# Storing the last tile's output from ScalarE's DMA queue, and issuing the modulation slabs without waiting for the constants

## The chip, the cores and the metric

The kernel runs as one program on the 8 cores of one Trainium2 chip. Each core has its own inputs and never talks to another one. The metric is device time in microseconds (us) of the slowest core. A core has five engines with an instruction stream each: TensorE (PE; its weight loads are shown apart as PEld), VectorE (DVE), ScalarE (ACT), GpSimd (POOL) and SyncE (SP). They meet only at semaphores. SP, ACT and POOL can issue DMAs. Here SP's DMAs run in the queue that the profile calls hardware_dynamic, POOL's in software_dynamic, and all of them share 16 DMA engines. ACT issues none in the kernel before.

## The reference, cut to what matters

One layer of a streaming encoder trunk is computed for two request groups with shared weights: four prompts of 8192 tokens and eight samples of 32 tokens, model width 1024.

```
shift1, scale1, gate1, shift2, scale2, gate2 = Linear(SiLU(c))     # per sequence, 1024 -> 6 x 1024
h  = RMSNorm(x) * (1 + scale1) + shift1
z  = h @ w_in                       # mLSTM q,k,v,o,i,f and sliding-window q,k,v
x  = x + gate1 * (concat(mLSTM(z), SWA(z)) @ w_out)
h2 = RMSNorm(x) * (1 + scale2) + shift2
x  = x + gate2 * (relu(h2 @ w_up)^2 @ w_down)        # x is the output y
```

The keys, values and recurrent states of both groups are outputs too.

## The kernel before

**Work of a core.** A core owns half a prompt (4096 tokens) as 8 main tiles of 512 tokens (`u` = 0 to 7), and one sample. Before the main tiles it runs a prefix pass over 8 tiles of 512 tokens (`xp`), which only builds the recurrent state. The residual of a main tile lives in `xr[u % 2]`, as 8 column blocks (`c` = 0 to 7) of 128 x 512 f32. The instruction order of each engine is written out by hand, one function for each engine; engines run ahead of each other as far as the semaphores allow.

**The head.** SP loads the constants (`cst`, one DMA, semaphore `ld_c`), then the first two prefix tiles `xp` (2 MB each) and some small states. POOL waits for `ld_c` (L1502), then issues the first four modulation slabs of `w_ada` (16 DMAs of 128 x 1024, cast to bf16, into `fs` and `h2T`; `load_wa`, L1500), and behind them the weights `w_k` and `w_v` (L1505, L1506). PE's `mod(j)` (L250) multiplies slab `j` with SiLU(c); VectorE adds the bias (`modT`), forms the scales `gam`, and ScalarE's `pre_pass` scales the first prefix tile (`sb_uT`, L629), on which all later matmuls stand. SiLU(c) needs the constants, the slabs don't. VectorE opens with a few memsets; the copy into `GA[:, 8:12]` waits for the memsets of `BM` and `GA` through the semaphore `d_gz`. Its helper `split` (three-part bf16 split of a row sum) counts its steps on `d_s1` or `d_s2`.

**The tail.** For each main tile the down projection runs over 8 column blocks of 32 matmuls (L499), each block with a weight slab of its own (`wdn_s`, 1 MB, loaded by SP into the two buffers `fs[q % 2]` as soon as the slab two before it is used up). VectorE adds block `c` into `xr` (L968, semaphore `d_y`), and POOL stores that block:

```
for c in range(KC):
    e.wait_ge(S("d_y"), 8 * u + c + 1)
    e.dma_start(out=ym_d[u, c], in_=xr[u % 2][:, c, :]).then_inc(S("st_ya" if c < 4 else "st_yb"), 16)
```

For tile 7 POOL first stores the final states (L1561 to L1566). At its end it waits until all its stores have landed (L1578 to L1585). After that every engine runs the closing drain of the block (shown at L1637) and they meet at a barrier that POOL collects and releases.

Of the kernel before, what the change touches and what calls it, by code (L numbers as in the profile page):

```python
# [13 lines left out]
KC = 8  # L14
# [15 lines left out]
def build_program(NM, NP):  # L30
    nc = bass.Bass("TRN2", target_bir_lowering=False)
    es = ExitStack()
    NPT, NMT = NP // 512, NM // 512
# [19 lines left out]
    ym_d = dout("ym", [NMT, KC, 128, 512]); ys_d = dout("ys", [128, KC, TS])  # L53
# [8 lines left out]
    with es:  # L62
        sems = {}

        def S(name):
            if name not in sems:
                sems[name] = es.enter_context(nc.semaphore(name))
            return sems[name]
# [21 lines left out]
        xr = [sb("xr%d" % i, [128, KC, 512], F32) for i in range(2)]  # L90
# [17 lines left out]
        rs1 = sb("rs1", [128, 128], F32); rs2 = sb("rs2", [128, 128], F32)  # L108
# [3 lines left out]
        GA = sb("GA", [128, 128], F32)  # L112
        A12, MB, RH = GA[:, 96:128], GA[:, 80:88], GA[0:4, 88:96]
        mu, M4, bm = GA[0:4, 77:78], GA[0:4, 78:79], GA[0:4, 79:80]
        BM = sb("BM", [128, 1], F32)
# [14 lines left out]
        rb1 = Pm[3][:, 0:384].rearrange("p (s t) -> p s t", t=128)  # L130
# [11 lines left out]
        NCONST = 1  # L142
# [482 lines left out]
        def scalar_program(e):  # L625
# [267 lines left out]
            for k in range(NBLK + 6):  # L893
# [58 lines left out]
                ffn(k, 15)  # L952
                ffn(k, 16)


        def vector_program(e):
            def tt(out, a, b, op, sem=None):
# [19 lines left out]
            def red(out, a, op, sem):  # L977
                e.tensor_reduce(out=out, in_=a, axis=AX.X, op=op).then_inc(S(sem), 1)  # L978

            nsp = {"d_s1": 0, "d_s2": 0}  # L980

            def split(dst, src, sem, done):
                n = nsp[sem]
                nsp[sem] = n + 3
                cp(dst[0], src, sem)
                e.wait_ge(S(sem), n + 1)
                tt(src, src, dst[0], ALU.subtract, sem)
                e.wait_ge(S(sem), n + 2)
                cp(dst[1], src, sem)
                e.wait_ge(S(sem), n + 3)  # L990
                tt(dst[2], src, dst[1], ALU.subtract, done)

            def r1(i_, T):
                e.wait_ge(S("a_sq1"), i_ + 1)
                if i_ > 0:
                    e.wait_ge(S("d_h1"), i_)
                red(rs1[:, 0:T], sqf[:, 0:8 * T].rearrange("p (t c) -> p t c", c=KC), ALU.add, "d_q1")
                e.wait_ge(S("d_q1"), i_ + 1)
                split([rb1[:, s, 0:T] for s in range(3)], rs1[:, 0:T], "d_s1", "d_r1")

            def h1(i_, x, dst, T):
                e.wait_ge(S("a_rs1"), 2 * i_ + 2)
# [229 lines left out]
            def r2(k):  # L1232
                T = Tk(k)
                e.wait_ge(S("a_sq2"), k + 1)
                if k > 0:
                    e.wait_ge(S("d_h2"), k)
                red(rs2[:, 0:T], sqf[:, 0:8 * T].rearrange("p (t c) -> p t c", c=KC), ALU.add, "d_q2")
                e.wait_ge(S("d_q2"), k + 1)
                split([rb2[:, s, 0:T] for s in range(3)], rs2[:, 0:T], "d_s2", "d_r2")

            def h2(k):
                T = Tk(k)
# [56 lines left out]
                e.memset(vsw[i][:], 1.0)  # L1299
            e.memset(Chat[:], 0.0)  # L1300
            e.memset(ones_b[:], 1.0)
            e.memset(BM[:], 0.0).then_inc(S("d_gz"), 1)
            e.memset(GA[:], 0.0).then_inc(S("d_gz"), 1)
            e.wait_ge(S("d_gz"), 2)
            cp(GA[:, 8:12], C["stm"], "d_chp")
            e.wait_ge(S("a_sil"), 1)
            ts(sil_t[:], sil_t[:], 1.0, ALU.add, "d_sil")
# [187 lines left out]
        def gpsimd_program(e):  # L1495
            def load_wa(j):
                if j >= 4:
                    e.wait_ge(S("p_mod"), j - 3)
                for h in range(4):
                    e.dma_start(out=wa[j % 4][:, 2 * h:2 * h + 2, :], in_=wada_d[j, :, 2 * h:2 * h + 2, :]).then_inc(S("ld_wa%d" % (j % 4)), 16)  # L1500

            e.wait_ge(S("ld_c"), 16 * NCONST)  # L1502
            for j in range(4):
                load_wa(j)
            e.dma_start(out=win[:, :, C_K:C_K + 512], in_=wk_d).then_inc(S("ld_wk"), 16)  # L1505
            e.dma_start(out=win[:, :, C_V:C_V + 512], in_=wv_d).then_inc(S("ld_wv"), 16)  # L1506
            e.wait_ge(S("ld_xr1"), 16 * (min(4, NPT) // 2))
            for j in range(4, 8):
                load_wa(j)
            e.dma_start(out=win[:, :, C_AK:NA], in_=wr_d).then_inc(S("ld_wr"), 16)  # L1510
            e.dma_start(out=win[:, :, NA:NIN], in_=winb_d).then_inc(S("ld_winb"), 16)
            e.dma_start(out=tblA[:], in_=tblA_d).then_inc(S("ld_tbl"), 16)
            e.dma_start(out=tblB[:], in_=tblB_d).then_inc(S("ld_tbl"), 16)
            for j in range(8, 12):
                load_wa(j)
            e.wait_ge(S("d_rp"), 4 * NPT)
            e.dma_start(out=wout[:], in_=wout_d).then_inc(S("ld_wout"), 16)

            def load_sl(q):
                src = wup_d[q] if q < 8 else wdn_d[q - 8].rearrange("p j n -> p (j n)").rearrange("p (a b) -> p a b", b=512)  # L1520
                e.dma_start(out=slab_s(q), in_=src).then_inc(S("ld_sl%d" % (q % 6)), 16)

            def store_sl(q):
                dst = wup_s[q] if q < 8 else wdn_s[q - 8].rearrange("p j n -> p (j n)").rearrange("p (a b) -> p a b", b=512)
                e.wait_ge(S("ld_sl%d" % (q % 6)), 16 * (q // 6 + 1))
                e.dma_start(out=dst, in_=slab_s(q)).then_inc(S("st_sl%d" % (q % 6)), 16)

            e.wait_ge(S("p_mod"), 12)
            for q in range(3):
                load_sl(q)  # L1530
            e.wait_ge(S("p_pkv"), 1)
            e.wait_ge(S("p_stp"), NPT)
            for q in range(3, 6):
                load_sl(q)
            for q in range(6):
                store_sl(q)

            e.dma_start(out=oks_d[0:128 - TS, :], in_=ck_d[TS:128, :]).then_inc(S("cc_out"), 16)
            e.dma_start(out=ovs_d[0:128 - TS, :], in_=cv_d[TS:128, :]).then_inc(S("cc_out"), 16)
            e.wait_ge(S("d_kn"), 1)  # L1540
            e.dma_start(out=oks_d[128 - TS:128, :], in_=knS).then_inc(S("kv_outs"), 16)
            e.dma_start(out=ovs_d[128 - TS:128, :], in_=vfS).then_inc(S("kv_outs"), 16)
            e.wait_ge(S("d_chat"), 1)
            e.dma_start(out=oCs_d.rearrange("h d v -> d h v"), in_=ChatS[:, :, 0:128]).then_inc(S("st_outs"), 16)
            e.dma_start(out=oms_d, in_=C["stm"][0:1, :]).then_inc(S("st_outs"), 16)
            e.wait_ge(S("d_nv"), 1)
            e.dma_start(out=ons_d, in_=nvec[:]).then_inc(S("st_outs"), 16)
            for q in range(6, 16):
                nm, v = used_s(q - 6)
                e.wait_ge(S(nm), v)  # L1550
                e.wait_ge(S("st_sl%d" % (q % 6)), 16 * (q // 6))
                load_sl(q)
                if q >= 9:
                    store_sl(q - 3)
            for q in range(13, 16):
                store_sl(q)

            for u in range(NMT):
                if u == NMT - 1:
                    e.wait_ge(S("d_kn"), 2)  # L1560
                    e.dma_start(out=okp_d, in_=knf[:, :]).then_inc(S("kv_outp"), 16)  # L1561
                    e.dma_start(out=ovp_d, in_=vf).then_inc(S("kv_outp"), 16)
                    e.wait_ge(S("d_nv"), 2)
                    e.dma_start(out=oCp_d.rearrange("h d v -> d h v"), in_=Chat[:, :, 0:128]).then_inc(S("st_outp"), 16)
                    e.dma_start(out=omp_d, in_=GA[0:1, 8:12]).then_inc(S("st_outp"), 16)
                    e.dma_start(out=onp_d, in_=nvec[:]).then_inc(S("st_outp"), 16)  # L1566
                for c in range(KC):
                    e.wait_ge(S("d_y"), 8 * u + c + 1)
                    e.dma_start(out=ym_d[u, c], in_=xr[u % 2][:, c, :]).then_inc(S("st_ya" if c < 4 else "st_yb"), 16)  # L1569
                    if c == 7 and u == 0:  # L1570
                        e.wait_ge(S("d_ys"), 8)
                        e.dma_start(out=ys_d, in_=xrs[:]).then_inc(S("st_ys"), 16)
                if u + 2 < NMT:
                    e.wait_ge(S("st_ya"), 64 * (u + 1))
                    e.dma_start(out=xr[u % 2][:, 0:4, :], in_=xm_d[u + 2, :, 0:4, :]).then_inc(S("ld_xm%d" % (u % 2)), 16)
                    e.wait_ge(S("st_yb"), 64 * (u + 1))
                    e.dma_start(out=xr[u % 2][:, 4:8, :], in_=xm_d[u + 2, :, 4:8, :]).then_inc(S("ld_xm%d" % (u % 2)), 16)
            e.wait_ge(S("st_ya"), 64 * NMT)  # L1578
            e.wait_ge(S("st_yb"), 64 * NMT)
            e.wait_ge(S("st_ys"), 16)  # L1580
            e.wait_ge(S("cc_out"), 32)
            e.wait_ge(S("kv_outs"), 32)
            e.wait_ge(S("kv_outp"), 32)
            e.wait_ge(S("st_outs"), 48)
            e.wait_ge(S("st_outp"), 48)  # L1585
# [172 lines left out]
```

## Time and profile before

| | us |
|---|---|
| median of 3 runs | 1825.98 |
| lowest, highest | 1824.86, 1828.13 |
| the profiled execution, device time | 1828.84 |
| its span, first to last instruction, slowest core (core 4) | 1827.3 |
| spans of the 8 cores | 1817.5 to 1827.3 |
| PE busy in it | 1675.5 |
| DVE, ACT, POOL busy | 1016.2, 814.8, 96.8 |

All times in rows count from the first instruction of the core's span. The profiled execution took 2.9 us more than the median of the runs, and 1.5 us more than its own span.

### The profile page before, as it was taken

The page shows a single profiled execution, that of the slowest core. Times are in us where ns is not written, and L with a number is a line of the kernel's source. Part 1 is how long each engine was busy: PE and PEld are TensorE (multiplying, and loading weights), DVE is VectorE, ACT ScalarE, POOL GpSimd, SP SyncE. Part 2 cuts the span into 40 slices and gives each one's busy share as a digit, 9 for nine tenths or more (in the row PEclk, how much of TensorE's full clock was granted, in tenths as well). Part 3 has the DMA queues.
Part 4 walks back from the last instruction along what each step waited for, and adds up shares of the span by engine and source line. Part 5 has one row for each costly group of instructions (what it writes and reads, how often), then busy time and mean ns, then how long its engine had stood idle before and what let it go on. Part 6 is the DMA issues. An engine that isn't in the chain of part 4 may idle for free.

```text
span 1827.3 us, 38861 instructions; the slowest of 8 cores (1817.5 to 1827.3 us)
## 1 busy us (share of the span) xinstructions
PE 1675.5 (92%) x13683; PEld 982.3 (54%) x13683; DVE 1016.2 (56%) x2805; ACT 814.8 (45%) x1532; POOL 96.8 (5%) x180
## 2 busy tenths in 40 slices
PE   1689977776999999999999999999999999999996
PEld 0345535665556555555565555555555555555443
DVE  4267656775655565556555655565556556554210
ACT  4577634553553355335533553455345434542210
POOL 2110011010000000000000000000000000000000
PEclk9999987887999999999999999999999999999998
DMA  9899768698334433343235333523353345224543
GB/s 193 194 202 214 162 103 218 126 200 230 105 105 128 152 130 105 128 153 125 105 128 165 113 105 128 173 105 105 128 174 106 105 132 169 92 88 150 175 152 124
DMA packets 49548, 260.11 MB, mean 142 GB/s; under 512 B 5712, under 2 KB 9712, under 8 KB 25680
## 3 DMA queue, kind: packets, MB, share of 16 engines
q1 hardware_dynamic: 25872, 172.79, 29.6%
q0 software_dynamic: 23488, 84.84, 21.2%
q8 instruction: 116, 1.90, 0.4%
q14 instruction: 72, 0.59, 0.1%
HBM read 260.99 MB, written 34.48 MB: 162 GB/s over the span
## 4 chain that ended last, share of the span: by engine, by line
PE 77%; DMA 9%; ACT 5%; DVE 4%; issue 4%; POOL 1%; DVEq 0%; ACTq 0%; POOLq 0%; SPq 0%
PE psp L499 24%; PE psp L477 20%; PE psp L242 14%; PE psp L461 6%; PE psp L328 6%; DMA sb_h2T<-w_ada 2%; DMA wdn_s<-sb_uT 2%; ACT sb_uT L629 2%; DMA wdn_s<-sb_fs 2%; ACT sb_PmA L629 1%; DMA sb_fs<-wup_s 1%; PE psp L441 1%; DMA sb_xr<-xp 1%; PE psp L429 1%; DMA sb_fs<-wdn_s 1%
## 5 line engine op out<-in xcount | busy, mean ns | idle before, releaser
L477 PE MATMUL psp<-sb_h2T,sb_fs 128*128 128x512 bf16 x2048 | 474.5, 380 | 7.6 <-DMA sb_fs<-wup_s 7.6
L499 PE MATMUL psp<-sb_uT,sb_fs 128*128 128x512 bf16 x2048 | 471.5, 379 | 0.9 <-DMA sb_fs<-wdn_s 0.8
L477 PEld LDWEIGHTS psp<-sb_h2T,sb_fs 128*128 128x128 bf16 x2048 | 192.4, 98 | 212.2 <-issue 13.6
L499 PEld LDWEIGHTS psp<-sb_uT,sb_fs 128*128 128x128 bf16 x2048 | 192.6, 98 | 206.7 <-issue 5.2
L968 DVE SCALAR_TENSOR_TENSOR sb_xr<-psp,sb_modT,sb_xr 128x128 f32<-128x128 f32 (+1 forms) x320 | 120.0, 425 | 290.2 <-PE psp L461 147.7
L629 ACT ACTIVATE sb_uT<-psp 128x512 bf16<-128x512 f32 x288 | 171.6, 596 | 242.4 <-PE psp L477 230.3
L242 PE MATMUL psp<-sb_win,sb_hT 128*128 128x512 bf16 (+3 forms) x1056 | 231.2, 364 | 19.1 <-ACT sb_PmA L629 18.5
L958 DVE TENSOR_TENSOR sb_uT<-sb_uT 128x512 bf16<-128x512 bf16 x256 | 108.2, 423 | 190.9 <-ACT sb_uT L629 188.7
L242 PEld LDWEIGHTS psp<-sb_win,sb_hT 128*128 128x128 bf16 (+1 forms) x1056 | 103.1, 100 | 127.2 <-issue 35.2
L629 ACT ACTIVATE sb_sq<-sb_xr 128x1024 f32<-128x1024 f32 x48 | 99.1, 2064 | 126.2 <-DVE sb_rs L978 95.5
L328 PE MATMUL psp<-sb_hT,sb_win 128*128 128x128 bf16 (+1 forms) x2112 | 126.5, 218 | 2.5 <-DVE sb_GA L958 2.5
L461 PEld LDWEIGHTS psp<-sb_PmA,sb_wout 128*128 128x128 bf16 x2112 | 121.2, 98 | 13.2
L242 PE MATMUL psp<-sb_win,sb_uT 128*128 128x512 bf16 (+1 forms) x520 | 126.8, 399 | 0.0
L461 PE MATMUL psp<-sb_PmA,sb_wout 128*128 128x128 bf16 (+1 forms) x2112 | 126.7, 218 | 0.0
L328 PEld LDWEIGHTS psp<-sb_hT,sb_win 128*128 128x128 bf16 x2112 | 119.7, 98 | 10.3 <-issue 4.0
L629 ACT ACTIVATE sb_Eo<-psp 128x512 f32<-128x512 f32 (+1 forms) x66 | 39.5, 598 | 152.0 <-PE psp L242 152.0
L1569 POOL DMA_DIRECT2D ym<-sb_xr x64 | 34.7, 542 | 1292.2 <-DVE sb_xr L968 1279.9
L629 ACT ACTIVATE sb_PmA<-psp,sb_rks 128x512 bf16<-128x512 f32 (+1 forms) x130 | 87.7, 675 | 18.7 <-PE psp L429 18.7
L242 PEld LDWEIGHTS psp<-sb_win,sb_uT 128*128 128x128 bf16 x520 | 51.6, 103 | 61.1 <-issue 12.6
L978 DVE TENSOR_REDUCE sb_rs<-sb_sq 128x128 f32<-128x1024 f32 (+1 forms) x66 | 78.3, 1186 | 3.6 <-ACT sb_sq L629 3.2
L629 ACT ACTIVATE sb_kT<-psp 128x512 bf16<-128x512 f32 (+1 forms) x33 | 19.4, 587 | 116.7 <-PE psp L328 116.7
L629 ACT ACTIVATE sb_sq<-sb_xb 128x1024 f32<-128x1024 f32 x32 | 66.0, 2062 | 0.0
(221 smaller groups left out, 1804.7 us busy)
## 6 DMA issues: line engine op xcount, KB each, us to landing
sb_fs<-wup_s SPq DMA_DIRECT2D x64, 1024.0 KB, 6.0
sb_fs<-wdn_s SPq DMA_DIRECT2D x64, 1024.0 KB, 6.5
sb_xr<-xp SPq DMA_DIRECT2D x8, 2048.0 KB, 14.1
sb_xb<-xmb SPq DMA_DIRECT2D x32, 512.0 KB, 8.6
ym<-sb_xr POOLq DMA_DIRECT2D x64, 256.0 KB, 5.7
sb_xr<-xm POOLq DMA_DIRECT2D x12, 1024.0 KB, 8.0
sb_fs<-w_ada POOLq DMA_DIRECT2D x24, 256.0 KB, 21.3
sb_h2T<-w_ada POOLq DMA_DIRECT2D x24, 256.0 KB, 26.2
```

What stands on the lines that cost most here:

```text
L242: i = e.matmul(pb[0:T, 0:ncols], lhsT=src[:, kc, :], rhs=win[:, kc, c0:c0 + ncols], start=(kc == 0), stop=(kc == KC - 1))
L328: i = e.matmul(pb[:, h * 128:h * 128 + T], lhsT=win[:, kc, c0 + h * 128:c0 + (h + 1) * 128], rhs=hTk(k)[:, kc, :], start=(kc == 0), stop=( ...
L429: i = e.matmul(o, lhsT=kTs[ks][r0:r0 + 64, kv, 0:Tb], rhs=qTs[r0:r0 + 64, 2 * kv:2 * kv + 2, 0:T], start=True, stop=True)
L441: i = e.matmul(pa[0:T, g * 65:(g + 1) * 65], lhsT=Pm[2 * kv + ti][0:Tb, g * 128:g * 128 + T], rhs=vsw[ks][0:Tb, kv, :], start=(ti == 0), s ...
L461: i = e.matmul(pb[:, cc * 128:cc * 128 + T], lhsT=wout[:, kc, c * 128:(c + 1) * 128], rhs=mixT[:, kc, 0:T], start=(kc == 0), stop=(kc == K ...
L477: i = e.matmul(pb, lhsT=fs[q % 2][:, kc, (s % 4) * 128:(s % 4 + 1) * 128], rhs=h2T[u % 2][:, kc, :], start=(kc == 0), stop=(kc == KC - 1))
L499: i = e.matmul(pb, lhsT=w[:, j, :], rhs=uT[:, j, :], start=(j == 0), stop=(j == 31))
L629: i = e.activation(out=out, in_=in_, func=func, **kw)
L958: i = e.tensor_tensor(out=out, in0=a, in1=b, op=op)
L968: i = e.scalar_tensor_tensor(out=out, in0=a, scalar=s, in1=b, op0=op0, op1=op1)
L978: e.tensor_reduce(out=out, in_=a, axis=AX.X, op=op).then_inc(S(sem), 1)
L1569: e.dma_start(out=ym_d[u, c], in_=xr[u % 2][:, c, :]).then_inc(S("st_ya" if c < 4 else "st_yb"), 16)
```

## The change

Four things are edited; the other loads, the matmuls and their order stay.

1. The 8 stores of main tile 7 leave POOL's program and stand at the end of ScalarE's, with a semaphore of their own (`st_yl`). ScalarE waits there until they have landed; POOL waits for the stores of tiles 0 to 6 only.
2. POOL no longer waits for the constants ahead of the first modulation slab.
3. `GA` is cleared in two pieces around columns 8 to 11, so that the copy into these columns no longer waits (`d_gz` is gone).
4. Both users of `split` count on one semaphore `d_sp`.

```
+            for c in range(KC):
+                e.wait_ge(S("d_y"), 8 * (NMT - 1) + c + 1)
+                e.dma_start(out=ym_d[NMT - 1, c], in_=xr[(NMT - 1) % 2][:, c, :]).then_inc(S("st_yl"), 16)
+            e.wait_ge(S("st_yl"), 16 * KC)
...
-            nsp = {"d_s1": 0, "d_s2": 0}
+            nsp = {"n": 0}
...
-                split([rb1[:, s, 0:T] for s in range(3)], rs1[:, 0:T], "d_s1", "d_r1")
+                split([rb1[:, s, 0:T] for s in range(3)], rs1[:, 0:T], "d_sp", "d_r1")
...
-            e.memset(BM[:], 0.0).then_inc(S("d_gz"), 1)
-            e.memset(GA[:], 0.0).then_inc(S("d_gz"), 1)
-            e.wait_ge(S("d_gz"), 2)
+            e.memset(BM[:], 0.0)
+            e.memset(GA[:, 0:8], 0.0)
+            e.memset(GA[:, 12:128], 0.0)
             cp(GA[:, 8:12], C["stm"], "d_chp")
...
-            e.wait_ge(S("ld_c"), 16 * NCONST)
             for j in range(4):
                 load_wa(j)
...
-                for c in range(KC):
+                for c in range(KC if u < NMT - 1 else 0):
                     e.wait_ge(S("d_y"), 8 * u + c + 1)
                     e.dma_start(out=ym_d[u, c], in_=xr[u % 2][:, c, :]).then_inc(S("st_ya" if c < 4 else "st_yb"), 16)
...
-            e.wait_ge(S("st_ya"), 64 * NMT)
-            e.wait_ge(S("st_yb"), 64 * NMT)
+            e.wait_ge(S("st_ya"), 64 * (NMT - 1))
+            e.wait_ge(S("st_yb"), 64 * (NMT - 1))
```

At the end of ScalarE's program (the last 32 activations are the relu of tile 7's up projection) the order of instructions differs in this piece, with the semaphore that each one waits for in brackets:

```order
@@ -1375,3 +1375,4 @@
 L629 ACTIVATE sb_rs<-sb_rs 128x128 [waits a_rs2]
 L629 ACTIVATE sb_uT<-psp 128x512 [waits p_up] x32
-L1637 UNCONDITIONAL_BRANCH
+L957 DMA ym<-sb_xr 128x512 [waits d_y] x8
+L1641 UNCONDITIONAL_BRANCH [waits st_yl]
```

The eight stores stand behind the last activation, and nothing of the program stands behind them but the branch to the closing drain.

At the start of POOL's program, before the change:

```order
L1650 UNCONDITIONAL_BRANCH [waits barrier_Pool_Activation_PE_DVE_SP_gather]
L1500 DMA sb_fs<-w_ada 128x1024 [waits ld_c]
L1500 DMA sb_fs<-w_ada 128x1024 x7
L1500 DMA sb_h2T<-w_ada 128x1024 x8
L1505 DMA sb_win<-w_k 128x8x512
L1506 DMA sb_win<-w_v 128x8x512
```

and with the change:

```order
L1654 UNCONDITIONAL_BRANCH [waits barrier_Pool_Activation_PE_DVE_SP_gather]
L1505 DMA sb_fs<-w_ada 128x1024 x8
L1505 DMA sb_h2T<-w_ada 128x1024 x8
L1509 DMA sb_win<-w_k 128x8x512
L1510 DMA sb_win<-w_v 128x8x512
```

The same 18 DMAs stand in the same order; only the wait of the first one is gone.

## Rows read from the trace of the kernel before

**Rows 1.** The page, its first line.
```profile
span 1827.3 us, 38861 instructions; the slowest of 8 cores (1817.5 to 1827.3 us)
```
**Rows 2.** Timeline, last 30 us: start us, us, engine line op, idle before and releaser.
```profile
1807.01 0.75 DVE L968 SCALAR_TENSOR_TENSOR sb_xr<-psp,sb_modT,sb_xr 128x512 f32<-128x512 f32 x1 [6.16 <-PE psp L499]
...
1813.92 0.75 DVE L968 SCALAR_TENSOR_TENSOR sb_xr<-psp,sb_modT,sb_xr 128x512 f32<-128x512 f32 x1 [6.16 <-PE psp L499]
1815.22 0.54 POOL L1569 DMA_DIRECT2D ym<-sb_xr  x1 [6.37 <-DVE sb_xr L968]
```
**Rows 3.** Chain of waits, ahead of its last piece: start us, us, what.
```profile
1814.72 0.51 issue
```
**Rows 4.** DMA issues from 1812 to 1818: KB each, us to landing.
```profile
ym<-sb_xr POOLq DMA_DIRECT2D x1, 256.0 KB, 2.6
```
**Rows 5.** Closing instructions (line 1637): count, duration ns min/median/max, first and last start.
```profile
L1637 POOLq EVENT_SEMAPHORE  x2: 17/17/17, 1827.1 to 1827.2; - x2
L1637 ACTq DRAIN  x1: 607/607/607, 1757.3 to 1757.3; - x1
L1637 SPq DRAIN  x1: 129/129/129, 1800.4 to 1800.4; - x1
...
L1637 POOLq DRAIN  x1: 8802/8802/8802, 1818.3 to 1818.3; - x1
```
**Rows 6.** The same line on core 0 (span 1820.0 us).
```profile
L1637 POOLq DRAIN  x1: 8802/8802/8802, 1811.0 to 1811.0; - x1
```
**Rows 7.** Busy us by stretch: PE, PEld, DVE, ACT, POOL; PEclk, DMA share, GB/s.
```profile
1817.90:1827.40 9.50, 0.00 (x0) 0.00 (x0) 0.00 (x0) 0.00 (x0) 0.00 (x0) 0.50 0.00 0
```
**Rows 8.** Chain of waits, around an SP DMA in the prefix pass.
```profile
100.42 0.02 SPq L1621
...
100.48 15.94 DMA sb_xr<-xp
```
**Rows 9.** All stores of `ym`: DMA time to landing.
```profile
DMA to landing us min/median/max: 2.3/5.7/9.1
```
**Rows 10.** DMA issues of the first 16 us: KB each, us to landing.
```profile
sb_cst<-cst SPq DMA_DIRECT2D x1, 279.5 KB, 3.0
```
**Rows 11.** POOL's timeline from 1700, its last DMA ahead of tile 7's stores.
```profile
1704.71 0.57 POOL L1566 DMA_DIRECT2D onp<-sb_cst  x1 [0.20 <-issue]
```
**Rows 12.** ACT's timeline to 1800, its last activation.
```profile
1757.30 0.60 ACT L629 ACTIVATE sb_uT<-psp 128x512 bf16<-128x512 f32 x1 [1.13 <-PE psp L477]
```
**Rows 13.** Tile `fs` from 1756 on: who waited for it, and its loads.
```profile
  PE psp L499: 0.8, 2
...
DMA to landing us min/median/max: 5.9/6.7/7.2
```
**Rows 14.** Chain of waits, first 62 us.
```profile
1.07 2.96 DMA sb_cst<-cst
...
4.66 4.41 POOL sb_fs L1500 x8
...
12.63 39.84 DMA sb_h2T<-w_ada
...
54.33 5.75 ACT sb_uT L629 x8
```
**Rows 15.** Busy us by stretch in the head, columns as in rows 7.
```profile
2.00:3.00 1.00, 0.00 (x0) 0.00 (x0) 0.00 (x0) 0.00 (x0) 0.00 (x0) 1.00 0.75 183
3.00:4.00 1.00, 0.00 (x0) 0.00 (x0) 0.00 (x0) 0.00 (x0) 0.00 (x0) 1.00 1.07 349
...
6.00:20.00 14.00, 0.00 (x0) 0.00 (x0) 4.25 (x9) 6.77 (x4) 8.92 (x16) 1.00 0.99 257
...
36.00:52.00 16.00, 3.90 (x66) 2.30 (x66) 8.59 (x13) 1.23 (x2) 0.00 (x0) 1.00 1.08 157
```
**Rows 16.** Waits in the first 60 us: us in total, times, longest.
```profile
DVE sb_PmA L978 <- ACT sb_sq L629: 15.5, 4, 8.2
ACT sb_uT L629 <- DVE sb_gam L968: 13.5, 1, 13.5
```

More of the change, by code:

```diff
@@ L978, in red @@
                 e.tensor_reduce(out=out, in_=a, axis=AX.X, op=op).then_inc(S(sem), 1)
-            nsp = {"d_s1": 0, "d_s2": 0}
+            nsp = {"n": 0}
             def split(dst, src, sem, done):
-                n = nsp[sem]
-                nsp[sem] = n + 3
+                n = nsp["n"]
+                nsp["n"] = n + 3
                 cp(dst[0], src, sem)
@@ L1238, in r2 @@
                 e.wait_ge(S("d_q2"), k + 1)
-                split([rb2[:, s, 0:T] for s in range(3)], rs2[:, 0:T], "d_s2", "d_r2")
+                split([rb2[:, s, 0:T] for s in range(3)], rs2[:, 0:T], "d_sp", "d_r2")
             def h2(k):
```

## The prediction

> **What bounds the kernel now.** I read the page first, then the end of the trace, then its first 60 us, since the change touches only these two places. The profiled execution took 1828.84 us for a span of 1827.3 [rows 1], on core 4. Between head and tail the kernel is a chain that the change doesn't reach; what counts is how late the head hands over to it, and how much comes after the last matmul.
>
> *The tail.* In the timeline [rows 2] VectorE starts the last column block at 1813.92 and ends at 1814.67 (13.92 + 0.75). POOL sees that, needs 0.51 us to start [rows 3], and issues the last store at 1815.22. It lands 2.6 us after that [rows 4], at 1817.8. So the computation and its output are done at 1817.8, but the span ends at 1827.3. The stretch from 1817.9 on holds no busy engine and no DMA at all [rows 7]: 9.5 us. The closing instructions say what fills it [rows 5]: POOL's drain starts at 1818.3 and takes 8.802 us; then come POOL's two barrier instructions (1827.1 to 1827.2) and the end. SP's drain took 0.129 us at 1800.4, ACT's 0.607 us at 1757.3: those engines stood at the barrier long before. On core 0 the same drain takes 8.802 us too, though it starts at 1811.0 there [rows 6]; the other six cores show 8802 ns as well. A duration equal to the nanosecond on cores that end 7 us apart looks like a fixed cost of POOL's own, not like a wait for something outside.
>
> *The head.* The chain [rows 14] goes from the constants (1.07, landed 2.96 us later) to POOL's first slab at 4.66, and from the sixteenth slab's issue at 12.63 through 39.84 us of DMA to 52.5; `pre_pass` starts at 54.33. ScalarE waits 13.5 us for it [rows 16], so slab 3 ends that wait last and the prefix tiles don't.
>
> **The change part by part.**
>
> *Stores of tile 7 on ScalarE's queue.* What is removed: POOL's eight waits and eight issues, and so POOL's presence at the end. POOL's last DMA is then the one at 1704.71 (0.57 us) [rows 11], of the final states. Even if that takes 9.1 us to land, the longest of all stores [rows 9], POOL's drain runs from about 1714 to 1723 and is over 90 us ahead of the end. Its cover is tile 7's down projection. Without that cover it costs its 8.8 us again.
>
> What is added: eight waits and DMA issues on ScalarE. Its last activation ends at 1757.90 [rows 12], the first store is due some 7 x 6.91 us ahead of 1814.67 (6.91 is the distance of the two VectorE rows of [rows 2]), about 1766. Behind the waits nothing is queued but the closing drain, so they delay nobody. No row shows a DMA of ScalarE's, so I bound it by SP's, the other engine whose DMAs need no POOL.
>
> - From VectorE's end to the issue: SP's wait ends at 100.42 and its DMA starts at 100.48 [rows 8], 0.06 us; with 0.05 until the semaphore is seen (POOL's issue time begins at 1814.72 [rows 3]) 0.1 us, against 0.55 on POOL (1814.67 to 1815.22). An upper bound is POOL's own 0.55.
> - From issue to landing: POOL's isolated 256 KB store took 2.6 us, its fastest 2.3 [rows 4, 9]; SP's isolated load of 279.5 KB took 3.0 [rows 10]. I take 2.6, the row of the same transfer; bounds 2.3 and 3.0, and 5.7 (the median of all stores [rows 9]) as a far end, which I hold unlikely, since no load of SP's is under way by then.
> - From landing to the end: one wait (0.05), a drain like SP's (0.13; upper bound ACT's 0.61 of [rows 5]) and the barrier, from 1827.1 to 1827.3 [rows 5], 0.25.
>
> The end is then 1814.67 + 0.1 + 2.6 + 0.05 + 0.13 + 0.25 = 1817.8, against 1827.3: **9.5 us less**. With the bounds: 9.8 less (landing in 2.3) to 8.2 less (0.55 to issue, 3.0 to land, drain 0.61); 5.5 less if the far end of 5.7 adds to these.
>
> The Trainium skill speaks against a gain here: "DMA: Bandwidth & Descriptors", section "Issuing engines are not separate DMA queues", says that DMAs of every issuing engine run on the same 16 engines and interleave, and that another issuer saves only the sequencer's time for the issue. By that alone the tail would gain the 0.45 us of the issue. The drain rows are why I go with more; that case is rival A.
>
> *Collision with the slab loads.* The first stores fall into SP's 1 MB loads, as before. These land in 5.9 to 7.2 us, median 6.7 [rows 13], and a slab's matmuls take 6.91, so there is hardly a margin; PE waited 0.8 us for them in all. The stores now start 0.45 us earlier after the same event and move the same bytes. I cost this at 0. If each of the five loads that meet a store lost the whole 0.45 us and none had margin, it would be 2.3 us; nothing excludes a gain of the 0.8 us that PE waits now.
>
> *No wait for the constants on POOL.* POOL could issue from the barrier on, like SP, which issues at 1.07 [rows 14]; with the 0.5 us that POOL needs to start [rows 3] that is about 1.55 instead of 4.66: 3.1 us earlier. But the slabs are not late because they are issued late: the sixteenth waits 39.84 us in the DMA [rows 14], and the DMA engines are full, share 0.99 from 6 to 20 us and 1.08 from 36 to 52 [rows 15]. From 3 to 4 us, ahead of the slabs, they already run at share 1.07 and 349 GB/s on the constants and `xp`, more than with the slabs (257 GB/s, then 157) [rows 15]. All these bytes must be moved ahead of slab 3 either way, so issuing earlier reorders them. What can be gained is idle DMA time, a quarter of the stretch from 2 to 3 us. I take **0**; upper bound the whole 3.1; lower bound a loss of 0.8, if 3.1 us at 349 GB/s turn into 3.1 us at 257 (the difference, 0.29 MB, takes 0.8 us at 349).
>
> The constants and `xp` come later instead. Of the constants VectorE needs all in its opening, and it then idles 8.2 us ahead of the first row sum [rows 16], so they may come that much later at no cost. Of `xp`, the 13.5 us of ScalarE's wait are the margin.
>
> *`d_gz`, the two memsets, `d_sp`.* One memset more and one wait less, some 0.1 us either way on VectorE, covered by the same 8.2 us. Both uses of `split` follow each other on VectorE in program order, so one counter waits for nothing that two did not. Cost 0.
>
> *Sum.* Against the profiled execution: 1828.84 - 9.5 - 0 = 1819.3. It was 2.86 us above the median of the runs, and the terms are the same in any execution (the drain above all), so on the median: 1825.98 - 9.5 = **1816.5 us**.
>
> **The rivals.** A time counts as unchanged within 0.2% (3.7 us), about what a measurement of this kernel can tell from no change.
>
> *A. The long drain stays at the end.* If POOL's drain can't end while any DMA of the core is under way, or ScalarE's drain becomes long because it now stands behind DMAs, the 8.8 us follow the last store wherever it was issued. The end loses only the issue (0.45) and POOL's walk through its waits (1817.8 to 1818.3, 0.45): 1825.98 - 0.9 = 1825.1. For it: all the rows show is that it stands after the last store. Against it: SP's drain of 0.129 us stands behind 1 MB loads, and 8802 on every core is no wait. Chance 0.07.
>
> *B. The slabs do come 3.1 us earlier*, and the chain hands that through: 1816.5 - 3.1 = 1813.4. For it: the chain names the constants and POOL's issues. Against it: the full DMA engines. Chance 0.10.
>
> *C. ScalarE's stores slow SP's slab loads.* In another hardware queue they may take turns with SP's packets in another way than POOL's did. Five loads meet a store. A load of 7.2 us, the longest now, costs 0.3 us; to lose the 9.5 us and 3.7 more, five loads would have to take 6.91 + 13.2 / 5 = 9.55 us each. From there on the kernel is slower: 1829.7 or more. Against it: 0.25 MB beside 1 MB, as before. Chance 0.03. A mild form, up to 8 us a load (5.5 us lost, 1822.0), gets 0.04.
>
> **How the numbers follow.** My forecast has the remaining 0.76, and 1816.5 is its time. Its own range is 1816.5 - 0.3 - 0.8 - 0.3 = 1815.1 to 1816.5 + 1.3 + 2.3 = 1820.1, with the bounds of the tail, the collision and the quarter of idle time. With B the low end is 1813.1 (1813.4 less the 0.3 of a faster landing). Half the distance of the lowest and the highest of the three runs from their median (1.1 and 2.1) comes on top for the median that is measured: 1812.5 to 1821.2, which leaves out A and C. Faster by over 0.2% means below 1822.3: forecast, B and the mild C, 0.90. Same: A, 0.07. Slower: C, 0.03.
>
> **What would show it.** Right: in the closing instructions POOL's drain of about 8.8 us stands near 1710 and nothing long stands at the end; the span ends about 3.1 us after VectorE's last block; the slabs start near 1.6 but slab 3 lands within 1 us of 52.5. Wrong: a drain of microseconds behind the last store (A), `pre_pass` starting near 51 (B), PE waiting several us for `fs` in the last tile (C), or a last store that takes 5 us to land.

## The result and the profile after

| | before | changed |
|---|---|---|
| median of the runs, us | 1825.98 | 1817.87 |
| ratio, 95% interval | | 0.9950 [0.9937, 0.9963] |
| span of the profiled execution, us | 1827.3 (core 4) | 1816.3 (core 3) |
| POOL's closing drain, us, and its start | 8.802 at 1818.3 | 8.153 at 1708.4 |
| from VectorE's last block to the end, us, mean of 8 cores | 12.69 | 2.43 |
| landing of the last slab ahead of `pre_pass`, us, mean of 8 cores | 52.20 | 51.30 |

The kernel is faster: 0.9950 of 1825.98 is 9.1 us less, with the interval from 6.8 to 11.5 (the medians alone lie 8.1 apart). The forecast was a median of 1816.5 us, in a range from 1812.5 to 1821.2. In some executions the cores of one die show a lower granted clock than the others (0.81 against 0.97 in one of the five of the changed kernel, which took 2093.43 us); ratios leave such executions out, medians do not. The last two lines of the table are worked out from the records of all 8 cores (end of the span less the end of the last `sb_xr` instruction of VectorE; landing of the sixteenth DMA of `w_ada`).

The closing instructions of the changed kernel answer to [rows 5] (count, duration in ns, first and last start):

```profile
L1641 POOLq EVENT_SEMAPHORE  x2: 17/17/17, 1816.2 to 1816.2; - x2
L1641 POOLq DRAIN  x1: 8153/8153/8153, 1708.4 to 1708.4; - x1
L1641 SPq DRAIN  x1: 94/94/94, 1797.8 to 1797.8; - x1
...
L1641 ACTq DRAIN  x1: 8/8/8, 1816.1 to 1816.1; - x1
```

POOL's drain is still there, but it is over at 1716.5, about 100 us ahead of the end. ScalarE's drain, once its own stores have landed, takes 8 ns. The timeline of the last 20 us answers to [rows 2]:

```profile
1797.41 0.75 DVE L973 SCALAR_TENSOR_TENSOR sb_xr<-psp,sb_modT,sb_xr 128x512 f32<-128x512 f32 x1 [6.15 <-PE psp L499]
1798.24 16.09 ACTq L957 DMA_DIRECT2D ym<-sb_xr  x3
...
1799.08 13.97 PE L499 MATMUL psp<-sb_uT,sb_fs 128*128 128x512 bf16 x64 [1.78 <-DMA sb_fs<-wdn_s]
1806.26 0.75 DVE L973 SCALAR_TENSOR_TENSOR sb_xr<-psp,sb_modT,sb_xr 128x512 f32<-128x512 f32 x1 [8.09 <-PE psp L499]
1813.16 0.75 DVE L973 SCALAR_TENSOR_TENSOR sb_xr<-psp,sb_modT,sb_xr 128x512 f32<-128x512 f32 x1 [6.15 <-PE psp L499]
```

The line of ScalarE's queue joins three issues; the first is 0.08 us behind VectorE's block (1798.16), where POOL took 0.55. VectorE's last block ends at 1813.91, and the span at 1816.3. The same lines show something less welcome: ahead of 1799.08 PE waited 1.78 us for a slab, and blocks 5 and 6 of this core lie 8.85 us apart (1797.41 to 1806.26) instead of 6.91. DMA issues of the end, answering to [rows 4] (KB, us to landing):

```profile
ym<-sb_xr ACTq DMA_DIRECT2D x1, 256.0 KB, 2.0
```

And the loads of `fs` from 1756 on, answering to [rows 13], on core 3:

```profile
  PE psp L499: 3.3, 2
...
DMA to landing us min/median/max: 5.4/5.9/8.4
```

The median load lands sooner than on core 4 before (5.9 against 6.7), the longest later (8.4 against 7.2), and PE waited twice for one, 3.3 us in all.

The head, chain of waits, answering to [rows 14]:

```profile
0.95 0.64 issue
1.59 4.41 POOL sb_fs L1505 x8
6.00 3.55 POOL sb_h2T L1505 x7
9.55 43.47 DMA sb_h2T<-w_ada
...
54.88 5.75 ACT sb_uT L629 x8
```

POOL issues 3.07 us earlier (1.59 against 4.66), the DMA time of the last slab grows from 39.84 to 43.47 us, and `pre_pass` starts at 54.88 against 54.33 (core 3 here, core 4 before).

### The profile page after: what moved, and what is told of

Read it like the earlier page. It is cut to its first block, busy times and chain, and to the rows that moved or that the text cites. A ratio compares the mean times of both kernels' runs of the same rounds, so it can differ in the third digit from the quotient of the medians.

```text
span 1816.3 us, 38861 instructions; the slowest of 8 cores (1805.1 to 1816.3 us)
## 1 busy us (share of the span) xinstructions
PE 1677.1 (92%) x13683; PEld 984.9 (54%) x13683; DVE 1016.4 (56%) x2806; ACT 815.7 (45%) x1532; POOL 92.3 (5%) x172
## 4 chain that ended last, share of the span: by engine, by line
PE 77%; DMA 8%; ACT 6%; DVE 4%; issue 4%; POOL 0%; DVEq 0%; ACTq 0%; POOLq 0%; SPq 0%
PE psp L499 24%; PE psp L477 20%; PE psp L242 13%; PE psp L328 6%; PE psp L461 6%; DMA sb_h2T<-w_ada 2%; ACT sb_uT L629 2%; DMA wdn_s<-sb_fs 2%; DMA wdn_s<-sb_uT 2%; ACT sb_PmA L629 1%; DMA sb_fs<-wup_s 1%; PE psp L441 1%; DMA sb_fs<-wdn_s 1%; PE psp L429 1%; DMA sb_xr<-xp 1%
## 5 line engine op out<-in xcount | busy, mean ns | idle before, releaser
L1573 POOL DMA_DIRECT2D ym<-sb_xr x56 | 30.4, 543 | 1188.4 <-DVE sb_xr L973 1176.1
```

## The experiments

All times are beside runs of the kernel before on the same chip; ratios are to these. The profiles are those of each kernel's slowest core.

**1. The tail alone.** The kernel before with the stores moved, and POOL's wait for the constants kept. One counter for `split` frees the semaphore that `st_yl` takes.

```
+            for c in range(0, KC):
+                e.wait_ge(S("d_y"), 8 * (NMT - 1) + c + 1)
+                e.dma_start(out=ym_d[NMT - 1, c], in_=xr[(NMT - 1) % 2][:, c, :]).then_inc(S("st_yl"), 16)
+            e.wait_ge(S("st_yl"), 16 * (KC - 0))
...
-                for c in range(KC):
+                for c in range(KC if u < NMT - 1 else 0):
```

> The kernel before with the stores of tile 7 on ScalarE alone (and one counter for split, to free a semaphore); POOL still waits for the constants. Drain theory (the gain is POOL's closing drain leaving the end, the head edit is worth nothing): 9.5 us less than before, ratio 0.9948, the same as the whole change; POOL's drain of about 8.2 us stands near 1710. Head theory (earlier slabs bring up to 3.1 us): only 6.4 us less, ratio 0.9965. Queue theory (only the faster issue counts): 1 us less, ratio 0.9995.

Measured: 1817.87 us beside 1827.73, ratio 0.9945 [0.9930, 0.9960]; POOL's drain takes 8.153 us and starts at 1710.9. The tail alone gives as much as the whole change, within the intervals.

**2. The head alone.**

```
-            e.wait_ge(S("ld_c"), 16 * NCONST)
             for j in range(4):
                 load_wa(j)
```

> The kernel before without POOL's wait for the constants, nothing else. Drain theory: no change, ratio 1.000; the sixteenth slab lands at 52 us (mean over the cores) as before, though it is issued 3.1 us earlier; 8.8 us of drain at the end. Head theory: the sixteenth slab lands near 49 and the time falls by 3.1 us, ratio 0.9983.

Measured: 1829.12 us beside 1827.73, ratio 1.0007 [0.9997, 1.0017]. The last slab lands at 52.54 (mean of the cores; 52.20 before). Its chain:

```profile
1.57 4.41 POOL sb_fs L1500 x8
5.98 3.56 POOL sb_h2T L1500 x7
9.54 41.70 DMA sb_h2T<-w_ada
```

Over all profiles of the study in which the small loads of experiment 4 are early, the landing is 52.46 with the wait (three profiles: before, 1 and 3) and 52.53 without it (six); single profiles lie between 51.3 and 53.6. The head edit is worth nothing that can be measured (at most 0.5 us by the interval), and the head theory falls.

**3. Only the last store on ScalarE.** As in 1, with 7 in place of 0: blocks 0 to 6 stay on POOL.

> The kernel before with only the very last store (block 7 of tile 7) on ScalarE; blocks 0 to 6 stay on POOL. Drain theory: POOL's drain starts when block 6 has landed, about 16.7 us ahead of the old end, and still ends last, about 7.3 us ahead of the old end: ratio 0.9960, POOL's drain of about 8.7 us is the last long thing and ScalarE stands at the barrier 2 us before it. Queue theory in which the gain is the last store's own faster way: the same 9.5 us as with all eight. If POOL's drain waits for the core's last DMA: it lasts about 16 us and only 1 us is gained.

Measured: 1820.74 us, ratio 0.9964 [0.9951, 0.9978]. The closing instructions of this kernel:

```profile
L1642 POOLq EVENT_SEMAPHORE  x2: 17/17/17, 1819.4 to 1819.4; - x2
...
L1642 POOLq DRAIN  x1: 8721/8721/8721, 1810.6 to 1810.6; - x1
...
L1642 ACTq DRAIN  x1: 8/8/8, 1816.2 to 1816.2; - x1
```

POOL's drain starts 0.7 us after its own last store, block 6, has landed (1809.9), runs on while ScalarE's store of block 7 is issued (1814.0) and lands (1816.1), and ends at 1819.3, 3.1 us behind ScalarE. It sets the end as soon as it has no cover: VectorE's last block is 5.63 us ahead of the end (mean), against 2.43 with all eight stores moved. The queue theory falls by this, and the form of rival A in which ScalarE's drain becomes long falls by its 8 ns. The form in which POOL's drain waits for other DMAs falls by the length: 8.153 us in the changed kernel, beside SP's loads, and 8.153 us in experiment 8, where no DMA is left.

**4. Two small loads late.** In the changed kernel SP's loads of the sample's states and tokens wait for the last slab; VectorE's wait for the states moves to their first use.

```
+            e.wait_ge(S("ld_wa3"), 64)
             e.dma_start(out=ChatS[:, :, 0:128], in_=stC_d.rearrange("h d v -> d h v")).then_inc(S("ld_st"), 16)
             e.dma_start(out=xrs[:], in_=xs_d).then_inc(S("ld_xs"), 16)
...
-            e.wait_ge(S("ld_st"), 16)
             cp(ChatS[:, :, 128], nvec[:], "d_n0")
...
                     e.wait_ge(S("d_n0"), 1)
+                    e.wait_ge(S("ld_st"), 16)
```

> The changed kernel with two small loads of SP (states of the sample, 256 KB in rows of 512 B, and its tokens, 128 KB in rows of 1 KB) issued only when the last slab has landed; VectorE's wait for the states moves to their first use. Volume theory (the slabs are late because of the bytes ahead of them in the DMA engines): the sixteenth slab lands 1 to 2.5 us earlier than in the changed kernel (mean 51.3 over the cores), and the kernel is faster than the changed one by up to that, 10.5 to 12 us less than before, ratio 0.9935 to 0.9943. Issue theory (the slabs' own queue sets their pace): no difference to the changed kernel, ratio 0.9948.

Measured: 1814.70 us beside 1827.73, ratio 0.9930 [0.9915, 0.9945]; the last slab lands at 49.66 (mean), 1.6 us earlier than in the changed kernel, though its issue stands at the same place:

```profile
1.60 4.41 POOL sb_fs L1505 x8
6.00 3.55 POOL sb_h2T L1505 x7
9.56 40.33 DMA sb_h2T<-w_ada
```

A single pair of profiles would not settle this, since they scatter by 2 us; but over the four with the small loads late (4, 7, 10 and 11) the mean is 50.57, and over the six with them early and no wait 52.53. So what else the DMA engines carry (here 384 KB less) moves the slabs' landing, as the volume theory says.

**5. More DMAs on POOL.** The changed kernel with each of POOL's 56 stores of tiles 0 to 6 cut in two, to see on what the drain's length hangs.

```
-                    e.dma_start(out=ym_d[u, c], in_=xr[u % 2][:, c, :]).then_inc(S("st_ya" if c < 4 else "st_yb"), 16)
+                    for p0 in (0, 64):
+                        e.dma_start(out=ym_d[u, c, p0:p0 + 64], in_=xr[u % 2][p0:p0 + 64, c, :]).then_inc(S("st_ya" if c < 4 else "st_yb"), 16)
```

> The changed kernel with each of POOL's 56 stores of tiles 0 to 6 cut into two stores of 64 partitions: 224 POOL DMAs in place of 168, the same bytes. The drains so far took 8.802 us behind 176 POOL DMAs, 8.721 behind 175 and 8.153 behind 168, 0.081 us for each DMA. Count theory: the drain takes 8.153 + 56 x 0.081 = 12.7 us. Bytes or fixed theory: about 8.2 us. In both it stands near 1710 and the time stays that of the changed kernel within 3 us, since it lies under tile 7's down projection.

Measured, in a single run: 1819.44 us.

```profile
L1642 POOLq DRAIN  x1: 9297/9297/9297, 1712.4 to 1712.4; - x1
```

Neither theory holds: the drain takes 1.14 us more than 8.153, a quarter of the 4.5 us that the count theory asks for. It starts about 100 us ahead of the end and lies under other work, as expected.

**6. Four slab buffers in tile 7.** In the changed kernel the slabs of tile 7 alternate between `fs` and two buffers in the space of `win`, which PE no longer reads, and SP loads them up to four ahead.

```
+        def in_win(q):
+            return q >= Q7 and q % 4 >= 2
...
+        def slab_m(q):
+            return slot_w[q % 2] if in_win(q) else fs[q % 2][:, :, :]
...
+                elif Q7 + 2 <= q < Q7 + 4:
+                    e.wait_ge(S("p_o"), NBLK + 1)
                 else:
-                    nm, v = slab_free(q - 2)
+                    nm, v = slab_free(q - 4 if q >= Q7 + 4 else q - 2)
```

> The changed kernel in which the 16 weight slabs of tile 7 go through four buffers (two more in the space of the input weights, which nothing reads by then) and are loaded up to four ahead. In the changed kernel the slowest core (3) waited 1.5 + 3.3 us for slabs in tile 7, where loads that met a store took up to 8.4 us, more than the 6.9 us of a slab's matmuls; the other cores 0 to 1.7 us. Collision theory: these waits go to 0 and the slowest core ends 1 to 3 us earlier: ratio to before 0.9930 to 0.9945. If another wait takes their place, or the waits of one run are chance: no difference to the changed kernel, 0.9945 to 0.995.

Measured: 1817.50 us beside 1829.27, ratio 0.9936 [0.9924, 0.9948]. VectorE's wait for PE in tile 7, on the slowest core of this kernel and then of the changed one (us in total, times, longest):

```profile
DVE sb_xr L990 <- PE psp L516: 48.9, 8, 6.2
```

```profile
DVE sb_xr L973 <- PE psp L499: 52.5, 8, 8.1
```

From the first to the last of the 8 blocks it is 48.28 us on every core here, which is the time of the matmuls alone. The waits for slabs in these blocks are gone; whether the time follows, this ratio alone doesn't settle, since its interval overlaps that of the changed kernel.

**7. Both.** Experiments 4 and 6 in one kernel.

> Four slab buffers in tile 7 and the two small loads late, both in the changed kernel. If both gains hold and lie on the path one after the other: 2 to 5 us less than the changed kernel, ratio to before 0.9915 to 0.9935. If the head's gain is given back in the weight stage near 440 us: the same as with four buffers alone.

Measured: ratio 0.9922 [0.9904, 0.9939], from three runs. The interval overlaps those of experiments 4 and 6, so it does not show that the two gains add up.

**8. The drain without its cover.** The changed kernel with one line more at the end of POOL's program.

```
             e.wait_ge(S("st_yb"), 64 * (NMT - 1))
+            e.wait_ge(S("st_yl"), 16 * KC)
```

> The changed kernel in which POOL waits, at its end, for ScalarE's last store too: it issues nothing more than in the changed kernel, but its closing drain starts when the last store has landed. Drain theory: the 8.15 us come back, the tail is about 10.8 us from VectorE's last block to the end (2.4 in the changed kernel, 12.7 before), the time about 1.9 us less than before: ratio 0.9990. Queue theory (the gain lay in the stores' own way through ScalarE's queue): the time stays that of the changed kernel, ratio 0.9950.

Measured: 1826.55 us beside 1828.13, ratio 0.9997 [0.9988, 1.0006]: the gain is gone, with the same stores in the same queue (the 1.9 us less that the drain theory still expected lie inside the interval).

```profile
L1642 POOLq EVENT_SEMAPHORE  x2: 17/17/17, 1824.7 to 1824.8; - x2
...
L1642 ACTq DRAIN  x1: 8/8/8, 1816.1 to 1816.1; - x1
L1642 POOLq DRAIN  x1: 8153/8153/8153, 1816.5 to 1816.5; - x1
```

VectorE's last block is 10.95 us ahead of the end (mean), against 2.43. This settles the cause of the gain: POOL's drain at the end or away from it.

**9 to 11. Three kernels beside each other.** The changed kernel, the one of experiment 4 and the one of experiment 7, unedited, on one chip.

> The changed kernel itself, on the same chip and beside the same runs of before as the next two. Drain theory: ratio 0.9945 to 0.995 as measured before.

> The changed kernel with the two small loads late (as e4), beside the changed kernel on the same chip. Volume theory: 1.5 to 3 us less than the changed kernel of this call. Issue theory, or a gain given back later: no difference.

> The changed kernel with four slab buffers in tile 7 and the small loads late (as e7), beside the changed kernel on the same chip. If the two gains add up: 3 to 5 us less than the changed kernel of this call. If the deeper buffers only move the wait: the same as with the small loads late alone.

| | median, us | ratio to before | last slab lands (mean) |
|---|---|---|---|
| changed kernel | 1819.44 | 0.9954 [0.9942, 0.9966] | 52.95 |
| small loads late | 1816.40 | 0.9940 [0.9927, 0.9953] | 50.15 |
| small loads late, four buffers | 1814.98 | 0.9932 [0.9920, 0.9944] | 51.42 |

The last kernel is the fastest of these three, 4.5 us below the changed one, whose fastest run (1817.22) is above its slowest (1816.83). How much of that is the loads and how much the buffers the neighbouring lines don't separate: their intervals overlap.

## Why the prediction was right, point by point

- **The drain: right, and the cause is shown.** It leaves the end (rows above), comes back when its cover is taken (8), and follows POOL's own last store (3). The prediction took its length for a fixed cost; it is 8.153 in place of 8.802 and goes with what POOL has stored. What the drain does in that time stays open.
- **The tail's size: 9.5 us forecast, 10.26 measured** (12.69 less 2.43), which is past the upper bound of 9.8. The parts (means of 8 cores): issue 0.08 us (0.1 forecast); landing 2.05 (2.6 forecast; below the lower bound of 2.3, which was POOL's fastest); from landing to the end 0.30 (0.43 forecast), the drain in it 0.008 (0.13 forecast). The landing is the term that was mis-sized: POOL's store of the same block took 2.66. The Trainium skill's "DMA: Bandwidth & Descriptors", section "Specifications", gives a first-byte latency of about 1 us on GpSimd's path and 0.6 on the path of SP and ScalarE. In the trace the first packet of the last store starts 1.09 us behind the issue on POOL, which agrees, and 0.82 on ScalarE, which is more than 0.6; here the measured figures count. They make 0.27 us of the 0.61 between 2.66 and 2.05; the rest comes behind it, as the packets themselves take 0.87 us in place of 1.14 and the landing follows the last one by 0.36 in place of 0.42.
- **The rule against a gain.** The Trainium skill's rule ("DMA: Bandwidth & Descriptors", section "Issuing engines are not separate DMA queues") is that another issuer saves only its issue time. The trace shows somewhat more. The queue by itself brought 1.1 us, by experiment 8's tail (10.95 against 12.69, and 0.65 of that is the shorter drain): 0.48 of it is the issue (0.08 against 0.56), 0.61 the faster landing. The rest of the gain at the tail, some 9 us, came from what POOL does after its last DMA.
- **Collision with the slab loads: this term was mis-sized.** It was costed at 0. The 8 blocks of tile 7 take 48.28 us without a wait, from the start of VectorE's first block to that of its last. With POOL's stores (before, 2 and 3) the mean over the cores is 48.41 to 48.73 and the longest core 48.81 to 49.87; with ScalarE's (the changed kernel twice, 1, 4, 5, 8 and 10) 48.73 to 49.22 and 49.77 to 52.65. That is 0.4 us on the mean core (48.96 against 48.53), 1.6 us on the core with the longest blocks (50.9 against 49.2), and 0.9 us on the core that ends last, which is the one that counts (50.0 against 49.15). So a mild slowdown of the kind that rival C names is there, far below its price of 5.5 us; on single cores its sign shows, as PE waits up to 4.4 us in all for slabs in these blocks (52.65 less 48.28), against 1.6 before. The prediction counts five loads that meet a store; in the traces it is six on every core, which makes its bound 2.7 in place of 2.3 us. A load that meets a store takes 5.93 us on the mean with ScalarE's stores and 5.69 with POOL's; the store is issued 0.86 us behind the load in place of 1.34. The store also comes in other packets, 128 of 2 KB in place of 64 of 4 KB (and 16 of 4 bytes in both). Whether the earlier start is the reason, or the packets, or the way the two queues take turns, no run separates.
- **The head: right.** Worth 0 by experiment 2, and the landing moves with the bytes ahead of it by experiments 4, 7, 10 and 11. Rival B falls.
- **The memsets and the counters** were costed at 0, and nothing in the trace speaks against it; they were not timed alone.
- **The sum.** 10.26 gained at the tail and some 0.9 lost on the core that ends last make 9.4 us; the three measurements give 9.1 (the result), 10.1 (experiment 1) and 8.4 (9). That the forecast of 9.5 comes this near is in part luck: it has two errors of opposite sign in it, 0.8 us too little at the tail and 0.9 us too little for the collision.

## What to carry to other kernels

Look at what stands between the last landed byte and the end of the span: an engine's closing drain is no busy time and shows in no group of costly instructions, yet here it was 8.8 us. Let GpSimd issue its last DMA early enough that its drain lies under other work, and give the last stores to another queue. A load that is issued earlier need not land earlier: here 3 us at the issue were worth nothing, since the DMA engines were busy (share 0.99 and 1.08 in [rows 15]), while taking 384 KB out of the slabs' way brought their landing forward by some 2 us.

## What the runs showed of the hardware

POOL's drain took 8.802 us behind 176 POOL DMAs, 8.721 behind 175, 8.153 behind 168: 0.081 us for each store of 128 rows that left. It was the same to the nanosecond on all 8 cores of a profile and wherever it stood. Cutting 56 stores in two added 1.144 us, 0.020 us for each DMA more, so it goes neither by the count of DMAs nor by their bytes alone. Nor can every DMA count 0.081 us, since 176 of them would make 14.3; what else sets the length stays open. The drains of SP (0.09 to 0.13 us) and ScalarE (0.008 us, after a wait for its stores) behind DMAs of their own show nothing of the kind.

From the end of the instruction that is waited for to the issue of the store it was 0.08 us on ScalarE and 0.56 on POOL; from there to the landing of an isolated 256 KB store 2.05 and 2.66 us (means of 8 cores). The same store went out as 128 packets of 2 KB from ScalarE and as 64 of 4 KB from POOL.
